# Partial sums of the modulation matrix-vector products: from TensorE to VectorE and GpSimd

### What does this kernel compute?

```python
# first block, end of each layer l
m = jnp.einsum('bsd,df->bsf', rms_norm(h, mlp_norm[l]), w_mlp_in[l])
m = jnp.square(jax.nn.relu(m))
h = h + jnp.einsum('bsf,fd->bsd', m, w_mlp_out[l])
...
# second block
silu_c = jax.nn.silu(c)
silu_cc = jax.nn.silu(c_ctx)
for l in range(DEPTH):
    mx = jnp.split((silu_c @ w_mod[l] + b_mod[l])[:, None, :], N_MOD, axis=-1)
    mc = jnp.split(silu_cc @ w_mod[l] + b_mod[l], N_MOD, axis=-1)
    zx = modulate(rms_norm_2(x, norm1_g[l]), mx[0], mx[1]) @ w_in[l]
```

### What was edited?

VectorE multiplies the row tiles of a 256-column piece of `w_mod` by the first condition's scalars and accumulates them, one fused instruction for each row tile. GpSimd does the same for the second condition, with one multiply and one add for each row tile. Both leave 128 partial sums in each column, of three such pieces in each half quarter (`mod_sum`). At the end of the half quarter TensorE sums over the partitions with a matrix of ones, four matmuls of 384 columns in four column groups; the rows are turned at the end of the next half quarter. The pieces of `w_mod` come in halves of four row tiles, 512 KB each, with two buffers. The last half quarter of each MLP is summed later, after the first products of the next layer. VectorE's loops over the tiles of a quarter are unrolled, `keep_busy` before the second block has 9 matmuls in place of 18, and the fixed weights of the second block's first layer are loaded after the last piece of `w_mod`.

```diff
-MOD_GROUP = 3
+MOD_HALF = 3
+MOD_HALVES = 2 * QUARTERS
+MOD_WIDE = 2 * P
...
-        mod_raw = sb("mod_raw", [P, MOD_GROUP, KT, P], scope=merge_scope)
-        mod_rows = sb("mod_rows", [P, MOD_GROUP * P], scope=merge_scope)
+        mod_raw1 = sb("mod_raw1", [P, KT, MOD_WIDE], scope=merge_scope)
+        mod_sum = sb("mod_sum", [P, 2, MOD_HALF * MOD_WIDE], scope=merge_scope)
...
+                def mod_part(q, half, part):
+
+                    group, k = divmod(part, 2)
+                    group += MOD_HALF * half
+                    rows = slice(KT // 2 * k, KT // 2 * (k + 1))
+                    for made in mod_made:
+                        sp.wait_ge(made, 2 * MOD_HALF * q + (MOD_HALF * MOD_HALVES * l + group + 1))
+                    cols = bass.ds(2 * MOD_HALF * MOD_WIDE * q + MOD_WIDE * group, MOD_WIDE)
+                    sp.dma_start(mod_raw[group % 2][:, rows], w_mod[:, rows, cols]).then_inc(mod_in[group % 2][k], 16)
...
-                                if w_mod is not None and n:
-                                    c = P * MOD_GROUP * (2 * KT // RAW * q + i) + P * (MOD_GROUP * KT // RAW * half + n - 1)
-                                    made = MOD_GROUP * (2 * KT // RAW * q + i)
-                                    sp.wait_ge(mod_made, made + (l * MOD_COLS + MOD_GROUP * KT // RAW * half + n))
-                                    sp.dma_start(mod_raw[:, n - 1], w_mod[:, :, bass.ds(c, P)])\
-                                      .then_inc(mod_in[n - 1], 16)
...
-            pool.wait_ge(mod_turned, 2 * KT // RAW * QUARTERS)
+
+            parts = [0]
+
+            def mod_half(half):
+
+                if half:
+                    pool.wait_ge(mod_summed, half)
+                for g in range(MOD_HALF):
+                    n = MOD_HALF * half + g
+                    raw = mod_raw[n % 2]
+                    for k in range(KT):
+                        if k % (KT // 2) == 0:
+                            pool.wait_ge(mod_in[n % 2][2 * k // KT], 16 * (n // 2 + 1))
+                        total = mod_sum[:, 1, MOD_WIDE * g:MOD_WIDE * (g + 1)]
+                        dst = mod_part[:, k % 2] if k else total
+                        if k == 1 and n:
+                            pool.wait_ge(mod_made[1], 2 + n)
+                        elif k > 2:
+                            pool.wait_ge(pool_linked, parts[0] - 2)
+                        product = pool.tensor_scalar(dst, raw[:, k], silu_parts[:, k, 1:2], None, ALU.mult)
+                        product.then_inc(pool_linked, 1)
+                        parts[0] += 1
+                        if k:
+                            pool.wait_ge(pool_linked, parts[0])
+                            last = pool.tensor_tensor(total, total, dst, ALU.add)
+                            if k < KT - 1:
+                                last.then_inc(pool_linked, 1)
+                                parts[0] += 1
+                    last.then_inc(mod_made[1], 1)
+
+            pool.wait_ge(silu_ready, 1)
+            for half in range(MOD_HALVES):
+                mod_half(half)
             pool.memset(rotated[:, :], 0.0).then_inc(rotated_clear, 1)
-            pool.wait_ge(mod_turned, 2 * KT // RAW * QUARTERS * DEPTH)
+            for half in range(MOD_HALVES, DEPTH * MOD_HALVES):
+                mod_half(half)
+            pool.wait_ge(mod_summed, DEPTH * MOD_HALVES)
...
-            def mod_product(b, group):
-
-                pe.wait_ge(mod_in[b], 16 * group + 16)
-                pe.wait_ge(mod_kept, MOD_GROUP * group + (b + 1))
-                for half in range(2):
-                    for lane in range(4):
-                        k = 4 * half + lane
-                        last = pe.matmul(ps[32 * lane:32 * (lane + 1), SCORE + b, 0:P], silu_parts[:, k, :],
-                                         mod_raw[:, b, k], start=(half == 0), stop=(half == 1))
-                last.then_inc(mod_made, 1)
-
-            def mod_turn(group):
-
-                pe.wait_ge(mod_kept, MOD_GROUP * group + 2 * MOD_GROUP)
-                for c in range(MOD_GROUP):
-                    last = pe.transpose(ps[:, ATT, P * c:P * (c + 1)], mod_rows[:, P * c:P * (c + 1)], ident[:, :])
+            def mod_sums(q, half):
+
+                ones = mats2[:, 0, 0:32] if half == DEPTH * MOD_HALVES - 1 else mats[:, 1, 0:32]
+                for made in mod_made:
+                    pe.wait_ge(made, 2 * MOD_HALF * q + (2 + MOD_HALF * (half + 1)))
+                for lane in range(4):
+                    x, v = divmod(lane, 2)
+                    last = pe.matmul(ps[32 * lane:32 * (lane + 1), TURN, 0:3 * P], ones,
+                                     mod_sum[:, v, 3 * P * x:3 * P * (x + 1)], start=True, stop=True)
+                last.then_inc(mod_summed, 1)
+
+            def mod_turn(q, half):
+
+                rows = last_rows if half == DEPTH * MOD_HALVES - 1 else mod_rows
+                pe.wait_ge(mod_kept, 2 * q + (half + 1))
+                for c in range(3):
+                    last = pe.transpose(ps[:, ATT, P * c:P * (c + 1)], rows[:, P * c:P * (c + 1)], ident[:, :])
                 last.then_inc(mod_turned, 1)
 
-            pe.sem_inc(mod_made, MOD_GROUP)
...
-                def mods(q, half, i, b):
-                    group = 2 * KT // RAW * q + i + (2 * KT // RAW * QUARTERS * s.layer + KT // RAW * half)
-                    if b == RAW - 2:
-                        for c in range(MOD_GROUP):
-                            mod_product(c, group)
-                    elif b == RAW - 1:
-                        mod_turn(group)
+                def mods(q, half):
+
+                    if half or not isinstance(q, int) or q:
+                        mod_turn(q, MOD_HALVES * s.layer + half - 1)
+                    mod_sums(q, MOD_HALVES * s.layer + half)
...
-                with pe.Fori(1, QUARTERS - (s is plan.layers[0])) as q:
+                mods(0, 1)
+                with pe.Fori(1, QUARTERS - 1) as q:
                     for half in range(2):
                         with pe.Fori(0, KT // RAW) as i:
                             for b in range(RAW):
                                 up_or_down(q, half, i, b)
-                                mods(q, half, i, b)
+                        mods(q, half)
...
-                    keep_busy(unused, 18)
-                pe.wait_ge(static_in, 64 * (s.layer + 1) + 16)
-                pe.wait_ge(second_const, 2)
+                    keep_busy(unused, 9)
+                    mod_sums(0, DEPTH * MOD_HALVES - 1)
...
+            def mod_rows_out(q, half):
+
+                rows = last_rows if half == DEPTH * MOD_HALVES - 1 else mod_rows
+                dve.wait_ge(mod_summed, 2 * q + (half + 1))
+                dve.tensor_copy(rows[:, :], ps[:, TURN, 0:3 * P]).then_inc(mod_kept, 1)
+
+            def mod_columns(l, q, half):
+
+                dve.wait_ge(mod_turned, 2 * q + (MOD_HALVES * l + half + 1))
+                parts = ps[:, ATT, 0:3 * P].rearrange("p (c x v s) -> p x c v s", c=3, x=2, v=2)
+                for x in range(2):
+                    to = mod[:, l, bass.ds(4 * MOD_HALF * q + (2 * MOD_HALF * half + 3 * x), 3), :]
+                    last = dve.tensor_copy(to, parts[:, x, :, :, 0])
+                return last
...
-                def mods(b, l, group):
-
-                    made = 2 * KT // RAW * QUARTERS * l + group
-                    if b == RAW - 2:
-                        for c in range(MOD_GROUP):
-                            dve.wait_ge(mod_made, MOD_GROUP * made + (c + 1 + MOD_GROUP))
-                            dve.tensor_copy(mod_rows[:, P * c:P * (c + 1)], ps[:, SCORE + c, 0:P]).then_inc(mod_kept, 1)
-                    elif b == RAW - 1:
-                        dve.wait_ge(mod_turned, made + 1)
-                        parts = ps[:, ATT, 0:MOD_GROUP * P].rearrange("p (c s x) -> p c x s", c=MOD_GROUP, x=32)
-                        dve.tensor_reduce(mod[:, l, bass.ds(MOD_GROUP * group, MOD_GROUP), :], parts[:, :, 0:2, :],
-                                          axis=AX.X, op=ALU.add)
+                def mod_products(q, half, j):
+
+                    for n in range(MOD_HALF * j, MOD_HALF * (j + 1)):
+                        g, k = divmod(n, KT)
+                        group = MOD_HALF * half + g
+                        if k % (KT // 2) == 0:
+                            dve.wait_ge(mod_in[group % 2][2 * k // KT],
+                                        16 * MOD_HALF * q + 16 * (MOD_HALF * QUARTERS * l + group // 2 + 1))
+                        raw, part = mod_raw[group % 2][:, k], silu_parts[:, k, 0:1]
+                        total = mod_sum[:, 0, MOD_WIDE * g:MOD_WIDE * (g + 1)]
+                        if k == 0:
+                            ins = dve.tensor_scalar(total, raw, part, None, ALU.mult)
+                        else:
+                            before = (KT - 1) * (2 * MOD_HALF * (QUARTERS * l) + group) + k
```

(149 more changed lines are left out.)

6 lines of the change are left out of this document (2 added, 4 removed).

### What does the profiler show before the change?

The page is one execution under the profiler, slowest core; times in us unless marked ns, Lnnn a source line. Parts: engine busy times, 40 slices in busy tenths (PEclk is TensorE's granted clock), DMA queues, the critical chain, the costliest instruction groups (busy, mean ns, idle before and its releaser), DMA issues.

```text
span 3539.4 us, 47123 instructions
## 1 busy us (share of the span) xinstructions
PE 3448.1 (97%) x17897; PEld 2712.7 (77%) x17897; DVE 1745.3 (49%) x2520; ACT 1376.9 (39%) x2048; POOL 6.2 (0%) x13
## 2 busy tenths in 40 slices
PE   8999999999999999999999999999999999999999
PEld 6565788788875657888888876688888886579998
DVE  6675434443466754344444657643323356844444
ACT  5554323322245643233222334532313334543334
POOL 0000000000000000000000000000000000000000
PEclk9999999999999999999999999999999999999999
DMA  4121233555531212335555210022222222023332
GB/s 131 52 62 57 83 96 110 148 156 153 149 105 53 65 51 81 99 112 155 153 178 157 84 56 3 8 60 62 63 61 64 61 76 71 4 60 94 92 94 89
DMA packets 577230, 310.27 MB, mean 88 GB/s; under 512 B 28400, under 2 KB 569024, under 8 KB 577088
## 3 DMA queue, kind: packets, MB, share of 16 engines
q1 hardware_dynamic: 576816, 308.18, 30.2%
q10 hardware_dynamic: 272, 0.13, 0.0%
HBM read 297.26 MB, written 2.10 MB: 85 GB/s over the span
## 4 chain that ended last, share of the span: by engine, by line
PE 90%; DVE 6%; ACT 3%; issue 1%; DMA 0%; SPq 0%; DVEq 0%; ACTq 0%
PE ps L1130 14%; PE ps L1132 14%; PE ps L1131 14%; PE ps L1441 11%; PE ps L1442 11%; PE ps L1443 10%; PE ps L1321 2%; PE ps L1650 2%; PE ps L1290 1%; PE ps L1215 1%; PE ps L1302 1%; PE ps L1583 1%; DVE cacc L2974 1%; PE ps L1318 1%; PE ps L1296 1%
## 5 line engine op out<-in xcount | busy, mean ns | idle before, releaser
L1811 ACT ACTIVATE whi<-wraw 128x1024 fp32r<-128x1024 f32 x448 | 470.6, 1052 | 541.9 <-DMA wraw<-in_w_mlp 244.8
L1130 PE MATMUL ps<-uhi,whi 128*128 128x512 f32 (+1 forms) x1456 | 606.3, 416 | 5.7 <-DVE wlo L2452 2.7
L2452 DVE TENSOR_TENSOR wlo<-wraw,whi 128x1024 fp32r<-128x1024 f32 x448 | 546.2, 1220 | 102.5 <-ACT whi L1811 97.1
L1132 PE MATMUL ps<-uhi,wlo 128*128 128x512 f32 (+1 forms) x1456 | 565.3, 388 | 0.0
L1131 PE MATMUL ps<-ulo,whi 128*128 128x512 f32 (+1 forms) x1456 | 564.5, 388 | 0.0
L1441 PE MATMUL ps<-u2hi,whi 128*128 128x512 f32 (+1 forms) x1216 | 388.2, 319 | 3.7 <-DVE wlo L2452 2.5
L1443 PE MATMUL ps<-u2hi,wlo 128*128 128x512 f32 (+1 forms) x1216 | 386.9, 318 | 0.0
L1442 PE MATMUL ps<-u2lo,whi 128*128 128x512 f32 (+1 forms) x1216 | 386.0, 317 | 0.0
L1442 PE MATMUL ps<-ylo,whi 128*128 128x512 f32 (+1 forms) x976 | 344.5, 353 | 0.0
L1441 PE MATMUL ps<-yhi,whi 128*128 128x512 f32 (+1 forms) x976 | 344.3, 353 | 0.0
L1443 PE MATMUL ps<-yhi,wlo 128*128 128x512 f32 (+1 forms) x976 | 342.2, 351 | 0.0
(11 more groups left out here) (338 smaller groups left out, 4597.8 us busy)
## 6 DMA issues: line engine op xcount, KB each, us to landing
wraw<-in_w_in SPq DMA_DIRECT2D x128, 512.0 KB, 3.6
wraw<-in_w_mlp SPq DMA_DIRECT2D x128, 512.0 KB, 3.8
mod_raw<-in_w_mod SPq DMA_DIRECT2D x96, 512.0 KB, 5.0
wraw<-in_w_mlp_in SPq DMA_DIRECT2D x64, 512.0 KB, 4.1
wraw<-in_w_mlp_out SPq DMA_DIRECT2D x64, 512.0 KB, 3.7
wraw<-in_w_branch SPq DMA_DIRECT2D x16, 512.0 KB, 3.4
wraw<-in_w_out SPq DMA_DIRECT2D x16, 512.0 KB, 3.7
wraw<-in_w_o SPq DMA_DIRECT2D x16, 512.0 KB, 3.6
```

The costliest lines, as they stand in the source:

```text
L1130: pe.matmul(bank, whs[:, i], x_hi[:, k], start=(i == 0), stop=False)
L1132: last = pe.matmul(bank, wls[:, i], x_hi[:, k], start=False, stop=(i == n - 1))
L1811: act.activation(whi[:, r], wraw[:, r], ACT.Copy).then_inc(w_hi, 1)
L2452: dve.tensor_tensor(wlo[:, r], wraw[:, r], whi[:, r].bitcast(F32), ALU.subtract).then_inc(w_split, 1)
```

### How long did it take before?

| | before |
|---|---|
| time, median of 3 runs | 3544.16 us |
| span of the profiled execution | 3539.4 us |
| TensorE busy | 3448.1 us (97%) |
| VectorE busy | 1745.3 us (49%) |
| ScalarE busy | 1376.9 us (39%) |
| GpSimd busy | 6.2 us, 13 instructions |
| granted TensorE clock | 9 of 10 or more in every slice |
| `wlo` from `wraw` and `whi` on VectorE, 128x1024 | 1220 ns each, 448 times |
| `mod_raw` loads | 96 of 512 KB, median 5.0 us to landing |

### What happened to the run time?

The kernel now needs 1.2% more time.

The changed kernel took 3585.06 us (median of 4 runs, 3583.73 to 3587.7) against 3544.1 us before (median of 4): 41 us slower, ratio 1.0119 with a 95% interval of 1.0106 to 1.0131. The profiled execution's span is 3585.9 us, against 3539.4 before.

What follows compares the result with a forecast made beforehand. TensorE was taken to bound both first-block MLPs. From 3544 us, 43 us of net work removed and 45 us of stalls gave 3546 us; 30 us for GpSimd made 3575 us, with 3525 to 3680 for 8 in 10.

Steps and rivals of the forecast that it cites:

- GpSimd's delay: In the half quarters of about 47 us, GpSimd may end its products after VectorE and stop TensorE: 30 us added.
- The work taken from TensorE: In both first-block MLPs, modulation products leave TensorE: 63 us removed, 20 us added for sums and turns, 43 us net.
- The wait behind VectorE's tail: Behind each eighth tile TensorE stalls for VectorE's last row products: 34 us in up halves, 11 in down halves, 45 together.

### Why was the prediction right or wrong?

The time was forecast as 3575 us with a range of 3525 to 3680, slower; it is 3585. The direction and the size were right, but the sum came close partly by luck: one term was missing and another too large. Without GpSimd's delay it gave 3546 us, and with GpSimd left one row product of eight the kernel took 3568, 22 us more; the missing term is the half clock, 21 us there. For GpSimd's delay it added 30 us, and the seven eighths of GpSimd's products that were left out account for 17.

In what follows a half quarter is eight output tiles of an MLP, an up half or a down half by its matrix.

**The work taken from TensorE: right.** The forecast was 63 us removed, 20 us added, 43 us net. With GpSimd left one row product of eight and VectorE's products moved ahead of the last two tiles, so that TensorE never waited for them, the kernel took 3497.9 us against 3542.7 before: 44.8 us.

**The wait behind VectorE's tail: right.** TensorE asks for the sums directly behind the eighth tile, while VectorE still has that tile and three row products to handle. The forecast was 4.3 us in an up half and 1.9 in a down half, 45 us. With GpSimd left one row product of eight the waits were 4.1 to 4.4 and 1.9 us, 45.0 us together; in the changed kernel, with both engines at work, 51.4 us.

**The 30 us put on GpSimd's pace: the step that failed.** GpSimd's multiply of 256 columns was estimated at 0.4 to 0.5 us and takes 0.92 us undisturbed and 1.22 us on average; the add was estimated at 0.6 to 0.9 and takes 0.86 us on average. So GpSimd needs 47 to 50 us for a half quarter, past the 31 to 45 us forecast and past the 44.9 us in which TensorE does a half quarter's work. Yet on top of VectorE's tail this adds little to the wait, because it runs beside that tail and not behind it: GpSimd ends 4 of the 14 waits, and the waits are 6.4 us longer with it than without it. It is a second limit almost at the same place. Leaving GpSimd one row product in eight gave back 17 us, and moving VectorE's products away from the last two tiles 6 us; both together gave 87 us. Seen from the kernel with neither (3497.9 us), VectorE's tail alone costs 70 us (3568.1) and GpSimd's pace alone 81 us (3579.0).

**The cost that the prediction lacked: the half clock.** TensorE's granted clock falls from 2.4 to 1.2 GHz during the wait or up to 0.8 us behind it, and comes back 3.4 to 6.2 us after the work does. A half quarter costs 50.73 us on average; 44.86 us of that is work at full clock, as in the kernel in which TensorE never waited, and 3.53 us waiting, and the 2.34 us left are the sums (1.44 us from start to start in place of 0.79) and the next matmuls (0.43 us apart in place of 0.23) at half clock. Over 14 half quarters that is 33 us; the clock's record gives 64 us of work at half clock behind the waits, so 32 us lost. That this is a cost of its own was shown with GpSimd's work nearly left out: idle matmuls in the wait raised the granted clock from 0.97 to 1.00 and took the kernel from 3568.1 to 3546.6 us. In the changed kernel itself they gave back only 9 us (3576.3), since GpSimd's pace keeps TensorE waiting.

**The account.** -45 us of work, +51 us of waiting, +33 us of half clock make +39 us, against +41 measured. The main cause of the slowdown is that the sums are asked for before either VectorE or GpSimd can have them, 14 times: VectorE because its last products stand behind the eighth tile, GpSimd because 48.4 us for a half quarter is more than TensorE's 44.9. The waiting and the slow restart after it cost 84 us, and the kernel with both tails out of the way (GpSimd one row product in eight, VectorE none behind the last two tiles) is 87 us faster than the changed one.

### What carries over to other kernels?

Work moved off the bounding engine pays only if that engine doesn't ask for it at once: finish the pieces a tile or two before they are asked for, as was tried here, or ask for them later, which was not tried. That helps against a tail. It does not help where the helping engine takes longer for its share of a stretch than the bounding engine for the stretch (GpSimd 48.4 us, TensorE 44.9): with VectorE's products moved forward alone the kernel still took 3579.0 us. Compare these two times first, with the helper's operations timed beside what else runs. Where two engines feed one wait, remove both tails in one experiment, since each hides what the other costs. Price an idle stretch of several microseconds of TensorE at more than its length: here each wait, 3.7 us on average (51.4 / 14), cost 2.3 us more behind it.

### What did the runs show of the hardware that was not expected?

- The clock fell to half in waits of 4.3 to 5.4 us, and also around waits of 2.2 and 2.7 us, and not each time for the same wait: with waits of 4.11 us in two up halves, the sums took 0.92 us in one and 1.51 us in another. With VectorE left one row product of eight, the clock stayed at 2.4 GHz around one wait of 3.38 us (sums 0.85 us) and fell around another (1.51 us).
- On GpSimd the 128x256 fp32 multiply by a scalar for each partition, with one input from SBUF, is slower (0.92 us at best) than the add with two inputs (0.72 us at best). VectorE's fused multiply and add of the same shape takes 0.485 us, so GpSimd needs 3.4 times as long for the same row product (0.92 + 0.72). The Trainium skill, "GPSIMD Engine Reference", section "Engine selection", gives about twice as slow for two inputs and roughly line rate for one. The add agrees roughly: 0.72 us against 0.42 us for VectorE's subtraction `ulo` of the same shape, 1.7 times. The multiply does not: VectorE's own takes 0.347 us undisturbed, and GpSimd's is 2.7 times as long; the measurement decides.
- A GpSimd operation can be held up for most of two VectorE operations (0.92 us became 2.42 us), and VectorE is held up as well: the same product took 622 ns on average beside GpSimd and 485 ns with GpSimd left one row product of eight.
